# One norm tile at a time: splitting the conv LayerNorm, its transposes and its SiLU in a two-layer encoder trunk

**Trace summary.** One profiled execution on the slowest core, in us unless ns is written; L12 is line 12 of the kernel. 1 busy time (PEld: TensorE's weight loads), 2 busy tenths in 40 slices (PEclk: granted clock), 3 DMA queues, 4 the chain that ended last, 5 costly groups with the idle time before them and its releaser, 6 DMA issues.

```text
span 470.5 us, 7765 instructions; the slowest of 8 cores (466.8 to 470.5 us)
## 1 busy us (share of the span) xinstructions
PE 443.9 (94%) x3068; PEld 366.7 (78%) x3068; DVE 328.0 (70%) x560; ACT 276.6 (59%) x425; POOL 13.7 (3%) x16
## 2 busy tenths in 40 slices
PE   4999999999989999999999999999779799999995
PEld 4889888888868967677787766998757578889883
DVE  1988356034562886977679661769977969998992
ACT  3941250133347667766467643588676699878972
POOL 1720000000000000000000000000000000000000
PEclk9999999999999999999999999999988899999998
DMA  7999992043200877878389999875543899989921
GB/s 208 333 246 318 320 338 79 0 148 123 89 1 2 256 236 266 262 251 252 111 251 322 346 299 331 269 265 180 202 157 125 267 312 311 335 290 320 355 100 45
DMA packets 19923, 104.94 MB, mean 223 GB/s; under 512 B 2352, under 2 KB 5296, under 8 KB 8752
## 3 DMA queue, kind: packets, MB, share of 16 engines
q1 hardware_dynamic: 19744, 104.28, 67.5%
q10 hardware_dynamic: 144, 0.18, 0.3%
HBM read 103.93 MB, written 0.52 MB: 222 GB/s over the span
## 4 chain that ended last, share of the span: by engine, by line
PE 78%; DVE 11%; ACT 5%; POOL 2%; DMA 2%; issue 1%; SPq 0%; ACTq 0%; DVEq 0%; POOLq 0%
PE ps L665 14%; PE ps L669 14%; PE ps L666 13%; PE ps L516 9%; PE ps L693 7%; DVE acc L1511 4%; PE ps L480 4%; PE ps L630 4%; POOL band_sumsq L435 2%; DVE w_lo L1370 2%; PE ps L611 2%; PE ps L531 2%; DMA x_raw<-in_x_band 2%; PE ps L545 1%; PE ps L678 1%
## 5 line engine op out<-in xcount | busy, mean ns | idle before, releaser
L1370 DVE TENSOR_TENSOR w_lo<-wring,w_hi 128x1024 fp32r<-128x1024 f32 (+1 forms) x148 | 167.4, 1162 | 32.4 <-ACT w_hi L997 29.9
L997 ACT ACTIVATE w_hi<-wring 128x1024 fp32r<-128x1024 f32 (+1 forms) x148 | 146.9, 1015 | 57.0 <-PE ps L669 55.1
L669 PE MATMUL ps<-w_hi,h_lo 128*128 128x512 f32 (+1 forms) x192 | 72.2, 376 | 2.5 <-DVE h_lo L1585 2.5
L665 PE MATMUL ps<-w_hi,h_hi 128*128 128x512 f32 (+1 forms) x192 | 74.1, 386 | 0.0
L666 PE MATMUL ps<-w_lo,h_hi 128*128 128x512 f32 (+1 forms) x192 | 71.9, 374 | 0.0
L669 PEld LDWEIGHTS ps<-w_hi,h_lo 128*128 128x128 f32 x192 | 36.5, 190 | 9.5 <-DVE h_lo L1585 3.0
L665 PEld LDWEIGHTS ps<-w_hi,h_hi 128*128 128x128 f32 x192 | 36.5, 190 | 8.7 <-issue 2.5
L666 PEld LDWEIGHTS ps<-w_lo,h_hi 128*128 128x128 f32 x192 | 36.6, 191 | 6.0
L665 PE MATMUL ps<-w_hi,a_hi 128*128 128x512 f32 x88 | 35.6, 405 | 0.0
L669 PE MATMUL ps<-w_hi,a_lo 128*128 128x512 f32 x88 | 34.7, 395 | 0.0
L666 PE MATMUL ps<-w_lo,a_hi 128*128 128x512 f32 x88 | 34.7, 394 | 0.0
(11 more groups left out here) (229 smaller groups left out, 702.3 us busy)
## 6 DMA issues: line engine op xcount, KB each, us to landing
wring<-in_w_up SPq DMA_DIRECT2D x40, 1024.0 KB, 7.6
wring<-in_w_dn SPq DMA_DIRECT2D x22, 1024.0 KB, 10.3
wring<-in_w_mix SPq DMA_DIRECT2D x13, 1024.0 KB, 15.7
wring<-in_w_conv SPq DMA_DIRECT2D x8, 1024.0 KB, 10.8
wring<-in_w_up_last SPq DMA_DIRECT2D x8, 512.0 KB, 6.3
wring<-in_w_proj SPq DMA_DIRECT2D x4, 1024.0 KB, 6.0
x_raw<-in_x_band SPq DMA_DIRECT2D x8, 352.0 KB, 8.6
bias<-in_near SPq DMA_DIRECT2D x1, 1024.0 KB, 20.2
```

Source lines behind the costliest of these rows:

```text
L665: pe.matmul(into, x_hi, w_hi[:, buf, cols], start=start, stop=False)
L669: return pe.matmul(into, x_lo, w_hi[:, buf, cols], start=False, stop=stop)
L997: se.activation(w_hi[:, buf, 0:words], unit_in(j), ACT.Copy).then_inc(hi_ready, 1)
L1370: ve.tensor_tensor(w_lo[:, buf, 0:words], unit_in(j), w_hi[:, buf, 0:words].bitcast(F32), ALU.subtract).then_inc(lo_ready, 1)
```

**Starting point.**

| what | value |
|---|---|
| time, median of 3 runs | 472.7 us |
| time of the profiled execution | 472.34 us |
| its span, slowest core | 470.5 us |
| TensorE busy | 443.9 us (94%) |
| VectorE busy | 328.0 us (70%) |
| ScalarE busy | 276.6 us (59%) |
| chain that ended last | TensorE 78%, VectorE 11%, ScalarE 5% |
| high parts of weights, ScalarE, L997 | 148 of 1015 ns |
| low parts of weights, VectorE, L1370 | 148 of 1162 ns |

**Computes.**

```python
def _conv_module(h, w1, b1, w_dw, b_dw, ln_g, ln_b, w2, b2):
    z = h @ w1 + b1
    a, g = jnp.split(z, 2, axis=-1)
    z = a * jax.nn.sigmoid(g)
    ...                                   # causal depthwise conv, width 31, + b_dw
    z = jax.nn.silu(_layernorm(z, ln_g, ln_b))
    return z @ w2 + b2                    # z: 1024 x 1024, w2: 1024 x 1024
```

**Modification.** VectorE normalises the eight tiles one at a time and counts up after each. TensorE turns each tile as soon as it is normalised. The turned tiles lie in other places: tiles 0 and 1 in banks of their own, tiles 2 to 4 in bank 7 and tiles 5 to 7 in bank 4, and ScalarE waits for all the tiles of a bank. ScalarE applies SiLU twice to each tile, once into the rounded `s_hi` and once into the full `s_all`. VectorE no longer copies `s_all` into `s_hi`; it only subtracts.

```diff
         def s_turn(n):
-            return ps[:, 5 + n // 3, (n % 3) * P:(n % 3 + 1) * P]
+            bank, at = ((5, 0), (6, 0), (7, 0), (7, 1), (7, 2), (4, 0), (4, 1), (4, 2))[n]
+            return ps[:, bank, at * P:(at + 1) * P]
+
+        S_TURNED = (1, 2, 5, 5, 5, 8, 8, 8)
...
-            for g in range(3):
-                pe.wait_ge(y_normed, g + 1)
-                for n in third(g):
-                    last = pe.transpose(s_turn(n), y_norm[:, n * P:(n + 1) * P], ident[:, :])
-                last.then_inc(s_turned, 1)
+            for n in range(NT):
+                pe.wait_ge(y_normed, n + 1)
+                pe.transpose(s_turn(n), y_norm[:, n * P:(n + 1) * P], ident[:, :]).then_inc(s_turned, 1)
...
             for n in range(NT):
-                se.wait_ge(s_turned, n // 3 + 1)
+                se.wait_ge(s_turned, S_TURNED[n])
+                se.activation(s_hi[:, n, :], s_turn(n), ACT.Silu, scale=gain("c_ln_g", n), bias=gain("c_ln_b", n)).then_inc(s_hi_ready, 1)
                 se.activation(s_all[:, n, :], s_turn(n), ACT.Silu, scale=gain("c_ln_g", n), bias=gain("c_ln_b", n)).then_inc(s_silu, 1)
...
-            for g in range(3):
-                words = len(third(g)) * P
-                ve.tensor_scalar(y_norm[:, 3 * g * P:3 * g * P + words], ps[:, y_bank(g), 0:words], small[:, 56:57], small[:, 59:60],
-                                 ALU.subtract, ALU.mult).then_inc(y_normed, 1)
             for n in range(NT):
+                ve.tensor_scalar(y_norm[:, n * P:(n + 1) * P], y_tok(n), small[:, 56:57], small[:, 59:60], ALU.subtract, ALU.mult
+                                 ).then_inc(y_normed, 1)
+            for n in range(NT):
+                ve.wait_ge(s_hi_ready, n + 1)
                 ve.wait_ge(s_silu, n + 1)
-                ve.tensor_copy(s_hi[:, n, :], s_all[:, n, :]).then_inc(s_hi_ready, 1)
-                ve.wait_ge(s_hi_ready, n + 1)
                 ve.tensor_tensor(s_lo[:, n, :], s_all[:, n, :], s_hi[:, n, :].bitcast(F32), ALU.subtract).then_inc(s_ready, 1)
```

**Estimate beforehand.** TensorE was taken to set the end, waiting first for the norm-to-tile chain, then for unit 4's low part. Terms of -0.25 and +0.4 were summed to +0.2 us, giving 472.8 us, range 471.2 to 474.5.

**Effect.** The edit hardly moved the run time (+0.19%).

The changed kernel takes 473.28 us (median of 20 executions, 472.72 to 474.05) against 472.47 us (20 executions, 471.27 to 473.11): a ratio of 1.0019, 95% interval 1.0012 to 1.0026. It is slower by 0.8 us, which is real and under half a per cent.

A forecast was written before the change was run, and what follows sets the result against it.

The forecast's parts named there:

- First product sooner by 0.2 to 0.3 us: At the projection's start, dropping the 0.23 us cast from the path lets TensorE's first product start 0.2 to 0.3 us sooner.
- the eighth transpose nearly becomes the new limit: Ahead of the first product, eight norm instructions take some 2.4 us, ending near 350.9, just before the first rounded tile.
- Tile by tile gives nothing by itself: Between norm and first SiLU, earlier tiles gain nothing, since a weight copy holds ScalarE until 350.7 us.
- Low part of unit 4 near 358.85, projection 0.2 us later: In the projection, eight more SiLUs (3.0 us) delay VectorE's low part to 358.85; the projection ends about 0.2 us later.
- Units 5 to 7: Later in the projection, VectorE's low parts follow at 1.15 us each against 1.4 of TensorE and just hold.
- TensorE waits about 0.4 us for the low part of unit 4, and the sum is +0.2 us: At weight unit 4, TensorE is there near 358.4 and waits until 358.85; sum -0.25 + 0.4 = +0.2 us.
- The clock gives nothing back, as VectorE stops TensorE at the same place: In the projection's first 4 us, sparing the 0.58 clock could return up to 1.7 us, but none reaches the end.
- The rival, a wait of over a microsecond that brings a second spell at low clock: Ahead of unit 4, a longer wait brings another 1.7 us spell, about 475.2 us; slower by over 0.5% got 0.10.
- Later copies and ring slots fall in slack: ScalarE's weight copies catch up in their slack, and ring slots freed 2.4 us later fall where transfers have room.

**Why the prediction was right in direction and short in size.**

Times below are counted from the norm's aggregate, the last statistics instruction before the norm, which both kernels do alike. The closing add is the second half of the residual add; it ends the projection. The low clock is TensorE's 1.2 GHz level, in a stretch of 4 us a granted clock of 0.57.

**The cause of the measured outcome.** The second SiLU per tile keeps VectorE's eight subtractions waiting, and the low part of weight unit 4 stands behind them in VectorE's order. It starts 9.96 us after the norm's aggregate instead of 7.71, and TensorE can't begin unit 4 before 11.2 us. In the kernel before, a core at full clock began it at 9.55 us and one with the low clock at 11.13. Shown from three sides: two SiLUs without the rest of the change took 473.38 us (1.0017); making VectorE late by two subtractions whose results nobody reads, with nothing of the change, took 473.33 us (1.0025); and the whole change with low parts 4 and 5 made earlier took 472.57 us (0.9999).

**First product sooner by 0.2 to 0.3 us.** It came 0.18 us sooner (3.73 against 3.91 us after the aggregate). The mechanism was right. The forecast said that the eighth transpose nearly becomes the new limit; the tile-by-tile norm took 2.64 us, not 2.4, and with the norm in three groups and two SiLUs the first product came at 3.65 us. That fits an eighth transpose that costs 0.08 us.

**Tile by tile gives nothing by itself.** Right: that half alone took 472.71 us, ratio 1.0001 (0.9992 to 1.0011), with the first product where it had been.

**Low part of unit 4 near 358.85, projection 0.2 us later.** Right for a core with the low clock, such as core 7, from which the prediction read its rows. The forecast puts the start of unit 4 at 11.3 us after the aggregate; it was 11.24. On cores with the low clock the closing add moved from 16.9 to 17.1 us. The low part itself started 2.25 us later instead of 2.46, as SiLU kept a pace of 0.35 us and not 0.37. Units 5 to 7 held, as forecast: once TensorE had begun unit 4, it waited for no further low part before the closing add.

**TensorE waits about 0.4 us for the low part of unit 4, and the sum is +0.2 us: this step failed.** It took the clock of 0.58 in the first 4 us from core 7 and applied it to all. Four of the eight cores had 1.00 there, reached unit 4 early and closed the projection at 15.3 us. For them the same fixed start of unit 4 is a wait of 1.53 us (core 6 of the changed kernel), and they close 1.8 us later. Only the one core of the changed kernel that had the low clock waited 0.4 us for that low part; the other seven waited 1.5 to 1.6. Averaged over the eight profiled cores the closing add moved by 1.0 us; the mean span of all cores moved by 1.0 us too (469.50 in 25 executions of the kernel before, 470.51 in 20 of the changed one, not taken side by side), and the mean span of the slowest core by 0.8 (470.74 and 471.51). The slowest moves less than the mean, which fits a kernel before whose slowest core mostly had a low-clock stretch already, at the projection or behind it; that last step is argued from the spans. The sum said +0.2 us (its terms give 0.15) and the kernel measured +0.8. The range of 471.2 to 474.5 us was wide enough for both.

**The clock gives nothing back, as VectorE stops TensorE at the same place.** Right, and stronger than it was meant: at either clock the projection now ends at 17.1 us. The prediction reasoned this for the change, but not its reverse, that the kernel before had the full clock on half of its cores and would now lose what that gave.

**The rival, a wait of over a microsecond that brings a second spell at low clock.** The wait came (1.53 us), the spell did not: the rest of the projection ran at 1.00, and the time stayed well under the 475.2 us of this rival. At the start of the feed-forward part the low clock was seen on all eight cores of the changed kernel, on all eight with two SiLUs alone, and on six of eight before; with VectorE alone made late, which gives the same wait, it was missing on two of eight. No run shows that the wait brings it.

The Trainium skill bears on this at two places. "TensorE: Matmul & The Clock Gate", section "What's actually happening", says that the number of slow matmuls differs from run to run for one and the same kernel. This case shows such a difference from core to core within one execution: 0.57 on four cores and 1.00 on four in the same 4 us; no comparison of whole runs was made here. The same page, section "Wait — 56ns, not 53.3ns?", gives 426.7 ns from start to start for 512 columns at the slow clock and 215.7 ns at the full one; the trace of the changed kernel has 427 ns (six intervals from 370.25 to 372.81 us on core 6) and, in the projection at full clock, 233 ns (21 intervals from 359.95 to 364.84 us). At the slow clock they agree, and at the full one the measured 233 ns counts.

**Later copies and ring slots fall in slack.** Right as far as the profiles show: from the closing add to the end, cores at a clock of about 0.66 in the 5 us at the feed-forward part's start took 105.9 to 106.1 us before (cores 1, 3, 5 and 7; cores 2 and 6 took 105.85 and 106.36) and 105.9 to 106.1 us after.

**What to carry to other kernels.**

An engine that shortens one hand-over may lengthen its whole queue: look at what stands behind the last waiting instruction, and ask when its consumer needs it. Here one rounding copy less per tile on VectorE was paid with SiLUs that held back four weight units, and moving two of those ahead of the last waits removed the loss. Before a stretch of the slowest core is taken as the kernel's, look at the same stretch on every core; where their clocks differ, a new fixed wait costs the fast cores most, and a gain shows in the slowest of eight only in part.

**What the runs showed of the hardware that was not expected.**

- Within one execution, the same instructions after the same waits ran on some cores at clock 1.00 over 4 us and on others at 0.57. It costs 1.6 us per spell (closing add at 15.3 or 16.9 us; from there to the end 104.3 or 105.9 us).
- After the same standstill of 2.5 us, the clock over the next 5 us was 1.00, about 0.66 or 0.50, depending on the core; at 0.50 the way to the end took 107.29 to 107.85 us. The 0.50 was seen on 5 of the 17 profiled cores that had closed the projection by 15.5 us and on none of the other 31. What picks the core was not isolated.
- A SiLU of 128x128 out of PSUM keeps a pace of about 0.35 us, whether it writes rounded or full values (four in 1.48 us, of which the last lasts 0.44). The norm's instruction on 384 columns lasts 0.67 us and the next starts 0.6 us after it (1.71 for two such and one of 256 columns); on 128 columns it lasts 0.40 us and the next starts 0.32 us after it (2.64 for eight), so three of 128 columns take some 0.96 us where one of 384 takes 0.6.
